# Identity products on TensorE in the head and the norms of a two-layer diffusion block

**Profiler page.** One profiled execution on the slowest core, in us unless ns is written; L12 is line 12 of the kernel. 1 busy time (PEld: TensorE's weight loads), 2 busy tenths in 40 slices (PEclk: granted clock), 3 DMA queues, 4 the chain that ended last, 5 costly groups with the idle time before them and its releaser, 6 DMA issues.

```text
span 749.2 us, 12445 instructions; the slowest of 8 cores (732.6 to 749.2 us)
## 1 busy us (share of the span) xinstructions
PE 684.1 (91%) x4371; PEld 613.2 (82%) x4371; DVE 464.3 (62%) x847; ACT 338.0 (45%) x591; POOL 56.2 (8%) x92
## 2 busy tenths in 40 slices
PE   0599999989999979989998999799989978899996
PEld 0255579879998879989998999799989978788885
DVE  2553989888889887237434443332146994588885
ACT  4545566666555657115102111392020015578772
POOL 0000000111111100010010111110000000022000
PEclk9989999999999989999999999999999997999999
DMA  8993011756665545699998999999957502899970
GB/s 238 320 331 141 29 22 44 186 153 174 164 177 167 166 159 167 186 303 341 314 329 304 319 339 340 336 326 347 342 223 245 198 1 76 311 313 332 353 300 28
DMA packets 34796, 171.28 MB, mean 229 GB/s; under 512 B 3728, under 2 KB 7984, under 8 KB 21168
## 3 DMA queue, kind: packets, MB, share of 16 engines
q1 hardware_dynamic: 21696, 125.66, 51.2%
q0 software_dynamic: 11520, 41.95, 17.3%
q10 hardware_dynamic: 1520, 2.89, 1.3%
HBM read 169.93 MB, written 0.54 MB: 228 GB/s over the span
## 4 chain that ended last, share of the span: by engine, by line
PE 56%; DMA 15%; DVE 13%; issue 10%; ACT 3%; SPq 1%; DVEq 0%; ACTq 0%; POOLq 0%
PE PS L813 9%; PE PS L832 6%; DMA ring<-units 6%; PE PS L845 6%; DMA prod<-ada 5%; PE PS L776 5%; PE PS L724 4%; PE PS L707 4%; DMA adar<-ada 4%; DVE arena L1438 3%; PE PS L576 3%; PE PS L800 3%; DVE wtt L1674 2%; PE PS L560 2%; PE PS L915 2%
## 5 line engine op out<-in xcount | busy, mean ns | idle before, releaser
L1284 DVE SCALAR_TENSOR_TENSOR adar<-adar,csil 128x1024 f32<-128x1024 f32 x62 | 75.5, 1220 | 35.8 <-DMA adar<-ada 35.6
L591 PE MATMUL PS<-u_low,ring_parts 128*128 128x450 f32 x192 | 70.3, 366 | 0.0
L1438 DVE SCALAR_TENSOR_TENSOR arena<-arena,few_s 128x1152 f32<-128x1152 f32 (+1 forms) x88 | 69.4, 849 | 0.8 <-DVE arena L1438 0.2
L1612 DVE SCALAR_TENSOR_TENSOR sm<-PS,mod,sm 128x158 f32<-128x158 f32 (+1 forms) x32 | 11.2, 364 | 86.2 <-PE PS L813 48.9
L494 POOL DMA_DIRECT2D adar<-ada x62 | 32.9, 531 | 406.8 <-DVE adar L1284 310.5
L813 PE MATMUL PS<-big,ring 128*128 128x158 f32 x384 | 54.1, 303 | 4.1 <-ACT zt L1225 4.1
L813 PEld LDWEIGHTS PS<-big,ring 128*128 128x128 f32 x384 | 53.6, 194 | 4.3 <-issue 4.3
L1706 DVE TENSOR_TENSOR w_lo<-ring,w_hi 128x2048 fp32r<-128x2048 f32 x20 | 45.8, 2292 | 12.0 <-ACT w_hi L1208 11.9
L1208 ACT ACTIVATE w_hi<-ring 128x2048 fp32r<-128x2048 f32 x20 | 38.4, 1920 | 17.8 <-PE PS L832 6.6
L1193 ACT ACTIVATE wd<-sm 128x158 f32<-128x158 f32 (+1 forms) x32 | 9.3, 318 | 81.9 <-DVE sm L1612 81.9
L1225 ACT ACTIVATE zt<-PS 128x158 f32<-128x158 f32 x32 | 9.5, 303 | 67.3 <-PE PS L800 38.9
(11 more groups left out here) (306 smaller groups left out, 1554.0 us busy)
## 6 DMA issues: line engine op xcount, KB each, us to landing
ring<-units SPq DMA_DIRECT2D x77, 1024.0 KB, 9.5
adar<-ada POOLq DMA_DIRECT2D x62, 512.0 KB, 5.9
big<-units SPq DMA_DIRECT2D x28, 1024.0 KB, 9.0
prod<-ada POOLq DMA_DIRECT2D x18, 512.0 KB, 15.5
big<-xT SPq DMA_DIRECT2D x8, 675.0 KB, 12.7
ring<-units SPq DMA_DIRECT2D x8, 512.0 KB, 5.1
abc<-acsD SPq DMA_DIRECT2D x8, 316.0 KB, 5.2
prod<-wb SPq DMA_DIRECT2D x2, 512.0 KB, 26.4
```

The lines of the kernel that those rows point to most:

```text
L591: pe.matmul(PS[:, b, 0:SEG], w_high[:, k, :], low, start=False, stop=False)
L1284: dve.scalar_tensor_tensor(out=w, in0=w, scalar=1.0, in1=csil[:, :], op0=ALU.mult, op1=ALU.mult, accum_out=mod[:, t:t + 1]).then_inc(S["ad ...
L1438: ins = dve.scalar_tensor_tensor(out=dst, in0=src, scalar=w, in1=dst, op0=ALU.mult, op1=ALU.add)
```

**Starting point.**

| | before |
|---|---|
| median of 3 runs | 751.1 us |
| the profiled execution's own time | 751.0 us |
| its span, slowest core | 749.2 us |
| spans of the 8 cores | 732.6 to 749.2 us |
| TensorE busy | 684.1 us (91%) |
| VectorE, ScalarE busy | 464.3, 338.0 us |
| mean granted TensorE clock, slowest core | 0.967 |
| the same, all cores | 0.967 to 0.986 |

**Task.**

```python
def rmsnorm(x, g):
    xf = x.astype(jnp.float32)
    y = xf * lax.rsqrt(jnp.mean(xf * xf, axis=-1, keepdims=True) + EPS)
    return (y * g.astype(jnp.float32)).astype(x.dtype)

def modulate(x, g, shift, scale):
    return rmsnorm(x, g) * (1 + scale) + shift

def conformer_conv(u, w_pw1, b_pw1, w_dw, b_dw, ln_g, ln_b, w_pw2, b_pw2):
    a = u @ w_pw1 + b_pw1
    a = a[..., :CONF_WIDTH] * jax.nn.sigmoid(a[..., CONF_WIDTH:])
    a = dwconv_centred(a, w_dw, b_dw)
    a = jax.nn.silu(layernorm(a, ln_g, ln_b))
    return a @ w_pw2 + b_pw2

def sq_relu_mlp(u, w1, w2):
    return jnp.square(jax.nn.relu(u @ w1)) @ w2

# layer 0: hybrid mixer (SSD heads and gating MLP), layer 1: conformer_conv
for i in range(DEPTH):
    sh1, sc1, g1, sh2, sc2, g2 = jnp.split(silu_c @ ada_w[i] + ada_b[i], 6, axis=-1)
    h = h + g1 * mixer_or_conformer(modulate(h, norm_mix_g[i], sh1, sc1))
    h = h + g2 * sq_relu_mlp(modulate(h, norm_mlp_g[i], sh2, sc2), mlp_w1[i], mlp_w2[i])
return rmsnorm(h, final_norm_g)
```

**Change tried.** A function issues float32 products of the identity with itself, 128 columns wide, into a bank that nobody reads at that point. It is called after each of the first two adaLN products and after their turns (5, 3 and 5 products), behind the sums of norms 0, 1 and 2 (7, 7 and 6), and at three points of the Conformer's norm: ahead of the sum's fifth tile, between the two sums, and behind the second (8, 6 and 10). Nothing waits for these products by a semaphore, and they wait for none.

```diff
+            def fill(n, bank):
+
+
+                for _ in range(n):
+                    pe.matmul(PS[:, bank, 0:P], ident, ident, start=True, stop=True)
+
...
             for j in range(AHEAD):
                 ada_products(j)
+                fill(5 - 2 * j, 4)
                 ada_turn(j)
+            fill(5, 4)
...
                 h_sums_last(0, WIN)
+                fill(7, 6)
                 full_unit(pe, UNIT_NO["w1_0", 0])
...
                 h_sums_last(2, P)
+                fill(6, 6)
                 for j in range(FIRST):
...
             h_sums_last(1, WIN)
+            fill(7, 6)
             full_unit(pe, UNIT_NO["pw1", 0])
...
             for k in range(KT):
+                if k == DIAG_TILES[0] - 1:
+                    fill(8, 0)
                 if k < DIAG_TILES[0]:
                     pe.wait_ge(S["c_ready"], k + 1)
...
             ins.then_inc(S["mean_done"], 1)
+            fill(6, 0)
             for k in range(KT):
                 pe.wait_ge(S["csq_ready"], k // 4 + 1)
                 ins = pe.matmul(PS[:, 7, 0:P], ones, sqw[:, k, 0:P], start=k == 0, stop=k == KT - 1)
             ins.then_inc(S["stat_done"], 1)
+            fill(10, 0)
             for m in range(KT):
```

**After the run.** The edit saved 0.94% of the run time.

The changed kernel takes 743.33 us (median of 4 runs, 742.29 to 745.44) against 750.96 (4 runs, 750.46 to 751.27). The ratio is 0.9906, with a 95% interval of 0.9889 to 0.9923: 7.6 us less, 7.1 by the ratio.

A forecast was written before the change was run, and what follows sets the result against it. TensorE, busy 91% of the span, was taken as the bound, at half clock behind five waits. Gains of 2.2 + 1.9 + 1.8 + 3.5 + 1.7 = 11.1 us, less 2.3, gave 742.3 us, range 739 to 747.

The forecast's parts named there:

- The head, 2.2 us less: Head, behind the wait for a weight unit: three pieces take 1.94, 1.27, 3.19 us against 1.04, 0.62, 2.50 at full clock.
- Norm 0 and norm 1, 1.9 and 1.8 us less: First 32 instructions behind each norm's wait: 6.21 and 6.10 us, expected 4.3 at full clock.
- The Conformer's norm and the projection behind it, 3.5 us less: Conformer's norm: 1.8 us from 16 instructions, 0.4 from the eight before, 1.3 from the projection fed by ScalarE.
- Norm 2, 1.7 us less: Behind norm 2: 48 instructions in 13.08 us against 2 x 5.57, 1.7 us gained with ScalarE's pace taken off.
- The products cost nothing: At all the filled waits: identity products, some 0.23 us each, cost nothing if they end inside their waits.
- The way to 756 us: Rival: fills don't hold the clock, take 0.45 us each, outlast waits by 0.5 to 1.7 us each; slower overall given 0.04.
- The 2.3 us taken off the sum of 11.1: Discount: VectorE's adaLN-tile waits between norm 0 and 477 us may absorb norm 0's gain, and a clock may still fall.

**Why the prediction was right or wrong.**

The main cause of the gain: TensorE no longer falls to the half clock behind its waits at the three norms and in the Conformer's norm. From the first matmul behind each wait, the work that the half clock covered took 6.05, 5.93, 30.97 and 12.92 us on the core that had been slowest, and 4.38, 4.38, 27.89 and 11.40 after: 7.8 us, of which the kernel's time shows 7.1 to 7.6 (751.0 to 743.3 us, ratio 0.9906, 0.9889 to 0.9923). With the head's products taken out these four are unchanged; with the Conformer's products alone only its own stage is short (27.91 us), and the others are as before; with the head's products alone none is, and the kernel gains nothing (ratio 1.0021, 0.9987 to 1.0055). The Trainium skill says in "TensorE: Matmul & The Clock Gate", section "HAM oscillation — how this bites in real kernels", that waits for data can throttle TensorE again so that the next tile starts cold, each time anew. The traces agree, and for waits on ScalarE too: at norm 0 on the slowest core before, the granted clock reads 1.00 in the wait and 0.50 from 1.3 us after the first product behind it. But there it fell on four of the eight cores and not on each.

**The head, 2.2 us less: wrong.** The prediction took the half clock behind the wait at 36.9 us (1.94, 1.27 and 3.19 us against 1.04, 0.62 and 2.50) as time that reaches the end, since the chain of waits had it. The clock was held on all cores but one (there it fell one product later, behind the new wait for the unit), but the next adaLN product starts when its 1 MB unit lands. By the records of the queue that was at 43.3 us on the slowest core before, when TensorE, at half speed, had finished its turn at the same time; after, TensorE finished 1.7 us earlier and the unit landed at 43.4. It was not hidden on every core: on three before, the unit had landed 1.6 to 2.1 us before TensorE came for it. Still the head, in the median of the cores, took 66.1 us before, 65.4 after, 65.6 with the head's products alone and 65.5 with them taken out again, each within a range of 2.5 to 4.3 us, so that no gain of theirs can be told. The chain names the engine that came last, by however little; it does not say how far behind the second was. With that unit loaded ahead of another 0.5 MB the step fell from 6.45 to 4.34 us by the products alone, so the mechanism was real, and only hidden; the whole head was then no shorter (66.1 us), as it waited longer for the unit before.

**Norm 0 and norm 1, 1.9 and 1.8 us less for the 32 instructions behind each:** 1.67 and 1.55 measured on the slowest core. The estimate of 4.3 us for 32 instructions at full clock was 0.1 too low, and it was compared with 6.2, an end of pipelined work, instead of the 6.05 to the next matmul's start. And it is not a gain on every core: behind norm 0 the clock had fallen on four of eight cores only (6.0 us there, 4.38 on the rest), behind norm 1 on seven. The slowest cores were mostly among those where it fell, so the kernel got nearly all of it.

**The Conformer's norm and the projection behind it, 3.5 us less:** 3.1. The estimate was summed from 1.8 for the second sum, 0.4 ahead of it and 1.3 for the projection. Up to the second sum it gave 0.2 on the slow core and 0.1 in the median, where 0.4 was counted. Across the second sum it gave 1.73 (1.8 counted), and the projection behind gave 1.15 (1.3). It was rightly read as fed by ScalarE, whose 8 results in 3.2 us set its first group at full clock.

**Norm 2, 1.7 us less for the 48 instructions behind it:** 1.5. ScalarE's pace was rightly judged: at full clock the first four products take 0.26 us longer than later ones (1.19 against 0.93 to the next four), and 0.24 had been taken off. The rest is again an end of pipelined work: 13.08 us was compared, and the step to the next piece's start is 12.92.

**The products cost nothing:** right. At the norms 0.4 to 0.7 us of each wait was left behind them; seven of them took 1.7 us, and at norm 0 the work behind the wait began 2.49 us after the sum's last product where it had been 2.48. The way to 756 us, products at half speed that outlast their waits, didn't come about, since the clock was still full when they began. Its price was added up wrongly, too: 57 products of 0.45 us in the waits given outlast them by some 9 us together, so 760.

**The 2.3 us taken off the sum of 11.1:** the main reason given was not borne out. It was that VectorE's wait for adaLN tiles could take back norm 0's gain. But the stretch from the end of norm 0's first 32 instructions to the second matrix of the MLP took 67.64 us before and 67.65 after in the median, and TensorE's wait in it 4.1 and 3.0 us on the core that had been slowest. The other reason, that a clock may still fall, held in part: behind that wait it had fallen on four cores and after the change fell on six, which makes the MLP's second half 1.6 us longer on such a core (76.0 against 74.4). The core that had been slowest was one of them both times.

So it was luck that the time came out within 1.1 us of the 742.3 predicted. The cause was right, but two errors met: a head of 2.2 us that didn't come and terms that were 1.1 us too large together, against a discount of 2.3 whose larger reason was not seen.

**What to carry to other kernels.**

Where TensorE is the bound, read the granted clock behind each of its waits, not only in it: a wait of 2 us that other engines set can cost nearly as much again in the work behind it (1.7 us here), and products that nobody reads, sized to end some 0.5 us ahead of the releaser, give that half back for nothing. Fill most of the wait; two products where six to ten fit gave about half the gain (0.8 to 5.9 of 7.1 us, by its interval). Before counting such a gain, look at what releases the *next* piece of work: if a transfer lands just when the slow engine arrives, the time saved becomes a wait for it, and the chain of waits alone doesn't show that.

**What the runs showed of the hardware that was not expected.**

- Whether the clock falls behind the same wait differs from core to core of one execution: behind norm 0, with the same 2.0 us of idle time, it fell on four of eight cores. Part of the spread between cores is of this kind: from norm 0 to the end it shrank from 5.7 to 2.9 us with the change.
- Two products of some 0.2 us each in waits of 1.7 to 2.8 us lowered how often it fell, to 2 to 4 of 8 cores at norm 0, norm 1 and the Conformer's second sum, but hardly at norm 2 (7 of 8). The four cores that kept the clock in that sum lost it at the wait behind.
- The head's first float32 products of 450 columns, the first work after 23 us of idle time, start 0.75 us apart (weight loads at 23.86, 24.61 and 25.36 us on core 6) and 5 us later 0.38 (28.25, 28.63). So TensorE begins at the half speed there, too. A reading of the granted clock gives 1.00 for the whole stretch, but the trace's first record of the clock starts at 27.85 us: ahead of it the durations are the only evidence. This is read from the trace of the kernel before and wasn't tested.
